# Fetching a step's two normed blocks by two transfers in an encoder layer on eight cores

**Profiler page.** One profiled execution on the slowest core, in us unless ns is written; L12 is line 12 of the kernel. 1 busy time (PEld: TensorE's weight loads), 2 busy tenths in 40 slices (PEclk: granted clock), 3 DMA queues, 4 the chain that ended last, 5 costly groups with the idle time before them and its releaser, 6 DMA issues. The chain is left out here.

```text
span 2336.6 us, 59307 instructions; the slowest of 8 cores (2311.5 to 2336.6 us)
## 1 busy us (share of the span) xinstructions
PE 2061.1 (88%) x16682; PEld 1294.2 (55%) x16682; DVE 1458.0 (62%) x3998; ACT 1335.6 (57%) x3120; POOL 900.0 (39%) x1790
## 2 busy tenths in 40 slices
PE   3247999889999999899999999898789999999998
PEld 2123666567666666666666666666444555555444
DVE  4426877676876877877776787684354444444464
ACT  6524877677777677777777777678452111111164
POOL 1225555555555555555555555452100000000036
PEclk9998999999999999999999999999899999999999
DMA  8643447436526436535544544543861322322013
GB/s 279 217 107 96 88 86 117 84 71 123 98 74 127 95 77 126 99 78 116 105 83 99 103 92 92 101 92 46 129 162 29 46 37 32 44 39 32 1 45 127
DMA packets 203694, 215.63 MB, mean 92 GB/s; under 512 B 78896, under 2 KB 139696, under 8 KB 203248
## 3 DMA queue, kind: packets, MB, share of 16 engines
q0 software_dynamic: 114000, 82.26, 25.6%
q1 hardware_dynamic: 89376, 129.57, 18.1%
HBM read 248.68 MB, written 36.70 MB: 122 GB/s over the span
## 5 line engine op out<-in xcount | busy, mean ns | idle before, releaser
L624 PE MATMUL psum<-W,hT 128*128 128x512 bf16 (+1 forms) x3200 | 917.7, 377 | 107.1 <-DMA hT<-hT_scr 66.3
L792 ACT ACTIVATE PT<-psum 128x512 bf16<-128x512 f32 x1088 | 628.0, 603 | 108.0 <-PE psum L697 102.5
L723 PE MATMUL psum<-V,PT 128*128 128x129 bf16 x4352 | 429.4, 221 | 43.1 <-ACT PT L792 38.5
L723 PEld LDWEIGHTS psum<-V,PT 128*128 128x128 bf16 x4352 | 324.6, 99 | 225.5 <-issue 83.4
L697 PE MATMUL psum<-QTz,KT 128*128 128x256 bf16 x2176 | 419.2, 275 | 0.0
L624 PEld LDWEIGHTS psum<-W,hT 128*128 128x128 bf16 x3200 | 280.3, 99 | 176.5 <-issue 134.0
L1562 ACT ACTIVATE sgC<-psum 128x436 bf16<-128x436 f32 (+1 forms) x110 | 58.8, 534 | 396.8 <-PE psum L1473 396.8
L697 PEld LDWEIGHTS psum<-QTz,KT 128*128 128x128 bf16 x2176 | 192.2, 98 | 135.5 <-issue 2.6
L1623 DVE TENSOR_TENSOR x<-psum,x 128x1024 f32<-128x1024 f32 x136 | 166.4, 1224 | 90.2 <-PE psum L1487 89.0
L1487 PE MATMUL psum<-Wd,actT 128*128 128x512 bf16 x748 | 180.4, 379 | 4.6 <-DVE x L1623 4.6
L1473 PE MATMUL psum<-mixT,Wu 128*128 128x436 bf16 (+1 forms) x880 | 181.2, 349 | 3.4 <-DVE actT L1616 3.4
(11 more groups left out here) (162 smaller groups left out, 3702.1 us busy)
## 6 DMA issues: line engine op xcount, KB each, us to landing
hT<-hT_scr SPq DMA_DIRECT2D x128, 512.0 KB, 4.3
W<-w_in POOLq DMA_DIRECT2D x32, 512.0 KB, 6.9
KcT<-ckT POOLq DMA_DIRECT2D x64, 256.0 KB, 5.6
Vc<-cvp POOLq DMA_DIRECT2D x64, 256.0 KB, 7.0
xt<-x_own SPq DMA_DIRECT2D x17, 512.0 KB, 5.8
k_own<-kf SPq DMA_DIRECT2D x136, 64.0 KB, 1.7
v_own<-zy SPq DMA_DIRECT2D x136, 64.0 KB, 1.9
xtc<-x_own SPq DMA_DIRECT2D x17, 512.0 KB, 7.8
```

Source lines behind the costliest of these rows:

```text
L624: mm = e.matmul(bank(b, 0, w), lhsT=hT[:, u % HT_SLOTS, 1 if kind == "O" else 0, kt, :], rhs=W[:, h % 2, kt, c0:c0 + w], start=(kt == 0), ...
L723: mm = e.matmul(bank(ob, m * 129, (m + 1) * 129), lhsT=PT[:, n % 4, k * 256 + m * 128:k * 256 + (m + 1) * 128], rhs=V[:, h % 2, 2 * g + k, ...
L792: e.activation(out=PT[:, n % 4, 0:w], in_=bank(b, 0, w), func=AF.Exp, scale=0.125).then_inc(exp_done, 1)
```

**Timings so far.**

| what | value |
|---|---|
| median of the runs (lowest to highest) | 2343.48 us (2343.33 to 2343.94) |
| the profiled execution's own time | 2338.14 us |
| its span on the slowest core (core 3) | 2336.6 us |
| spans of all cores | 2311.5 to 2336.6 us |
| PE, DVE, ACT, POOL busy, share of the span | 88%, 62%, 57%, 39% |
| normed blocks: issues, KB each, median time to landing | 128 of 512 KB, 4.3 us; 8 of 256 KB, 3.8 us |

**Task.**

```python
h = rmsnorm(x, g_norm)
z = h @ w_in                        # q, k, v of attention; q, k, v, gate of retention; two branch gates
qa = rmsnorm(qa, g_qn); ka = rmsnorm(ka, g_kn)
qr = rotary(qr, pos);   kr = rotary(kr, pos) * R_DK ** -0.5
o_a = diff_out(diff_attn_prompt(qa, ka, va, lam), ...)     # chunk-causal, two softmax maps per head
o_r = ret_out(retention_prompt(qr, kr, vr), ...)           # chunkwise recurrent
x = x + (sigmoid(gate_a) * o_a + sigmoid(gate_r) * o_r) @ w_o
x = x + (silu(rmsnorm(x) @ w_ff_gate) * (rmsnorm(x) @ w_ff_up)) @ w_ff_down
x = x + sigmoid(rmsnorm(x) @ w_ple_gate) * (p @ w_ple)
# the same for x_sample, whose attention also reads a cache of 2048 frames and whose retention starts from a state
# outputs: y, and the new normed keys, values and retention states
```

**Patch.** The fetch of a step's blocks becomes two transfers with semaphores of their own, one for the own block and one for the other. In the iteration of step u SyncE first writes the keys of step u-1, then asks for the other block of step u+2 as soon as O of step u is done, and after the state transfers of t = 3 asks for the own block of step u+2 as soon as Y of step u is done; then come the values of step u. The keys of the last step are written after the loop. On TensorE, O waits for the other block's count and X for the own block's, which `fetch_counts` works out. At the start the blocks of steps 0 and 1 are asked for as before, each as two transfers, the other block first.

```diff
--- before.py
+++ after.py
@@ -239,6 +239,13 @@
     return 50 * h + 3 * t + "OXY".index(kind)
 
 
+def fetch_counts(first):
+
+    return {(other, u): sum(1 for v in range(u % HT_SLOTS, u + 1, HT_SLOTS) if v >= first and not (other and v % NOWN == SAMP))
+            for other in (False, True) for u in range(NSTEP)}
+
+
+FETCHED = fetch_counts(0)
 GA_RING, R_RING, Q_RING = 12, 11, 11
 SCALE_RING = 7
 
@@ -517,7 +524,7 @@
         "consts_in", "lprod", "lred", "lex", "ldif", "lam", "gains", "pads_set", "ov_set")
     mrow_in, tri_in, rot_set = sem("B_mrow_in"), sem("B_tri_in"), sem("B_rot_set")
     w_got, kc_in, vc_in, k_out, v_out = [slots(n, 2) for n in ("w_in", "kc_in", "vc_in", "k_out", "v_out")]
-    ht_in = slots("ht_in", HT_SLOTS)
+    ht_in = [slots("ht_own_in", HT_SLOTS), slots("ht_oth_in", HT_SLOTS)]
     s0_in, ret_s_out, ret_p_out = sems("s0_in", "ret_s_out", "ret_p_out")
     proj_filled, proj_drained, x_filled, x_drained, S_done, AT_done = sems("proj_filled", "proj_drained", "x_filled", "x_drained", "S", "AT")
     s_filled, exp_done, pv_done, oa_drained = sems("s_filled", "exp", "pv", "oa_drained")
@@ -566,16 +573,19 @@
     with nc.Block() as block:
         def sync_engine(e):
             q = Need(e)
-            def fetch_hT(u):
-                h, t = divmod(u, NOWN)
-                n = 2 if t < SAMP else 1
-                if u >= HT_SLOTS:
-                    q.wait_ge(proj_filled, fill_no("Y", *divmod(u - HT_SLOTS, NOWN)) + 1)
-                e.dma_start(out=hT[:, u % HT_SLOTS, 0:n, :, :], in_=hT_scr[2 * t:2 * t + n].rearrange("b p (k c) -> p b k c", k=8)).then_inc(
-                    ht_in[u % HT_SLOTS], 16)
+            def fetch_hT(u, j):
+
+                t = u % NOWN
+                if u < NSTEP and (j == 0 or t < SAMP):
+                    if u >= HT_SLOTS:
+                        v = u - HT_SLOTS if j == 0 or (u - HT_SLOTS) % NOWN < SAMP else u - HT_SLOTS - 1
+                        q.wait_ge(proj_filled, fill_no("O" if j else "Y", *divmod(v, NOWN)) + 1)
+                    e.dma_start(out=hT[:, u % HT_SLOTS, j, :, :], in_=hT_scr[2 * t + j].rearrange("p (k c) -> p k c", k=8)).then_inc(
+                        ht_in[j][u % HT_SLOTS], 16)
 
             for u in range(HT_SLOTS):
-                fetch_hT(u)
+                for j in (1, 0):
+                    fetch_hT(u, j)
             for dst, src in [(cosT[:, :, :, :], c_cos), (sinT[:, :, :, :, :], c_sin), (dec[:, :, :], c_dec), (cat[:, :, :], c_cat),
                              (rdec[:, :, :], c_rdec), (chn[:, :, :], c_chn), (ov[:, :], c_ov), (smask[:, :], c_smask),
                              (gsubs[:, :], bc_rows(g_sub.tensor, 0, 128)), (grns[:, :], bc_rows(g_rn.tensor, 0, NH * 128)),
@@ -583,11 +593,17 @@
                 e.dma_start(out=dst, in_=src).then_inc(consts_in, 16)
             for j in range(3):
                 e.dma_start(out=G[:, j, :], in_=bc_rows((g_k if j else g_q).tensor, 0, 64)).then_inc(consts_in, 16)
+            def write_keys(u):
+                h, t = divmod(u, NOWN)
+                q.wait_ge(kf_done, u + 1)
+                e.dma_start(out=k_own[t * 128:(t + 1) * 128, h * 128:(h + 1) * 128], in_=kf[:, u % 2, :]).then_inc(k_out[u % 2], 16)
+
             for u in range(NSTEP):
                 h, t = divmod(u, NOWN)
                 tok = slice(t * 128, (t + 1) * 128)
-                if 1 <= u < NSTEP - HT_SLOTS + 1:
-                    fetch_hT(u + HT_SLOTS - 1)
+                if u:
+                    write_keys(u - 1)
+                fetch_hT(u + HT_SLOTS, 1)
                 if t == 3 and h:
                     q.wait_ge(x_drained, SHARED["MS", h - 1])
                     e.dma_start(out=ret_s[h - 1], in_=s0h[:, :, :].rearrange("d s e -> d (s e)")).then_inc(ret_s_out, 16)
@@ -596,10 +612,10 @@
                 if t == 3:
                     q.wait_ge(ret_s_out, 16 * h)
                     e.dma_start(out=s0h[:, :, :], in_=sr[h].rearrange("d (s e) -> d s e", s=4)).then_inc(s0_in, 16)
-                q.wait_ge(kf_done, u + 1)
-                e.dma_start(out=k_own[tok, h * 128:(h + 1) * 128], in_=kf[:, u % 2, :]).then_inc(k_out[u % 2], 16)
+                fetch_hT(u + HT_SLOTS, 0)
                 q.wait_ge(proj_drained, fill_no("Y", h, t) + 1)
                 e.dma_start(out=v_own[tok, h * 128:(h + 1) * 128], in_=zy[:, u % 2, 0:128]).then_inc(v_out[u % 2], 16)
+            write_keys(NSTEP - 1)
             q.wait_ge(x_drained, SHARED["MS", NH - 1])
             e.dma_start(out=ret_s[NH - 1], in_=s0h[:, :, :].rearrange("d s e -> d (s e)")).then_inc(ret_s_out, 16)
             q.wait_ge(Sf_done, 2 * NH)
@@ -618,7 +634,7 @@
                 b, c0, w = 6 + f % 2, {"O": WO_, "X": WX, "Y": WY}[kind], 448 if kind == "O" else 512
                 if p == 0:
                     q.wait_ge(w_got[h % 2], 64 * (h // 2 + 1))
-                    q.wait_ge(ht_in[u % HT_SLOTS], 16 * (u // HT_SLOTS + 1))
+                    q.wait_ge(ht_in[kind == "O"][u % HT_SLOTS], 16 * FETCHED[kind == "O", u])
                     q.wait_ge(proj_drained, f - 1)
                 for kt in (2 * p, 2 * p + 1):
                     mm = e.matmul(bank(b, 0, w), lhsT=hT[:, u % HT_SLOTS, 1 if kind == "O" else 0, kt, :], rhs=W[:, h % 2, kt, c0:c0 + w],
```

**Predicted.** TensorE's hand-ordered work bounds the kernel, with `hT` fetched late behind the key write. Core 6: 53.7 + 6 - 10 = 50 us gained, so it ends last; profiled 2283.6 plus 5.3 gives 2289 us, range 2268 to 2303.

**Outcome.** New time over old: 0.9741, so faster.

The changed kernel takes 2281.05 us in the median (2279.63 to 2289.11) against 2343.4 for the kernel before, a ratio of 0.9741 (95% interval 0.9718 to 0.9763). 2289 was forecast. The profiled execution took 2280.57 us.

What follows compares the result with a forecast made beforehand.

Steps and rivals of the forecast that it cites:

- the sum for core 3: 66.3 us of block waits removed, plus 9 for clock, less 10 for new waits: 65 us, 2336.6 to 2271.
- The waits for blocks go: TensorE's waits for `hT` in attention, behind SyncE's key write, are removed: 66.3 us on core 3, 53.7 on core 6.
- the new wait on TensorE: X now waits for its own block's count, 136 times; taken as 0, at most 27 us.
- The opening: Before 240 us VectorE sets the pace: 7.2 us a step, 23 us saved over seven steps, the wait itself.
- New waits: After removed waits TensorE waits for softmax weights instead: 10 us taken, between 0 and 22.
- the sign of being right: In the profile after, TensorE's waits for softmax weights rise by no more than 15 us.
- The clock: Woven stretch regains clock lost after waits: 9 us core 3, 6 core 6, at most 13; opening's 0.84 left out.
- The core that ends last: Core 6 gains 50 us, from 2332.2 to 2282, and ends last; the profiled span falls by 54.6.
- The upper bounds: Slow end of the median, 2312 us: core 6 gains 32, with 22 us of new waits and no clock.
- rival 1: TensorE stops at softmax weights or turns instead, opening keeps 9 us a step: 2303 to 2331 us, chance 0.24.
- The clock did not fall with denser work: Rival claim: denser matmuls lower the woven stretch's clock, about 2365 us at 0.93; chance 0.07 with anything like it.
- The fourth rival: Better than forecast: no new waits and the opening at 6.4 us a step, under 2268 us; chance 0.03.

Runs made afterwards that it cites:

- the pair of runs on one chip: The changed kernel, 0.9772, and the kernel before with keys written a step later and one transfer for both blocks, 0.9769, timed on one chip.
- second timing: The changed kernel timed again, nothing altered, against the kernel before on the same chip: ratio 0.9772.

**Why the prediction was right, and where its steps missed.**

The cause and the direction were right, and the size within 8 us. Of the three terms of the sum for core 3, two came to about half of what was measured, with opposite signs, so that the sum is closer than its parts.

**The waits for blocks go: shown.** 66.3 us forecast, no row left. That the key write was the cause is shown by the kernel that moves it alone, with the fetch behind the values (0.9776, at most 6.7 us of waits on a core). The forecast did not separate this from the split: its leads are those of the halves, and the pair, asked for one step ahead, is early enough too. For the new wait on TensorE it put nothing, and the pair of runs on one chip agrees. It held that a half would have 14 us in the woven part, against a landing of at most 8.2, and some 9 in the opening, against 6.3. The longest landing is now 11.0 us (median 3.3), longer than the bound taken from the earlier trace rows; no wait for it is listed. The section of the Trainium skill from which the forecast estimated landings, "DMA: Bandwidth & Descriptors", "Anatomy of one DMA", gives its fit for transfers that GpSimd issues, while SyncE issues these. The estimates of 3.2 us for the pair and 2.6 for a half stand beside medians of 4.3 and 3.3 here.

**The opening: the size came out, in part by luck.** 7.2 us a step forecast, 7.3 measured. The forecast took the saving to be the wait alone. In the seven steps 20.2 us of waits for `hT` went, 7.2 us came back as waits for `knb` and for softmax weights, and TensorE's busy time fell by 8.7 us (52.65 to 43.95, with 294 and 304 records). VectorE is busy for 44.1 of the 51.1 us and TensorE for 43.9, so which of the two is the bound now is not shown. The runs show only that VectorE's order no longer matters once the fetch is out of the ring, and that one wait of the turns takes the place of another.

**New waits: mis-sized.** 10 us forecast, some 19 on core 3: 15 in the woven part, where the bound of 22 held, and 4 in the opening, for which the sum had none. 15.8 are for softmax weights, just over the 15 that were given as the sign of being right.

**The clock: the opening was wrongly left out.** The sum had 9 us for core 3, all in the woven part, and 8.7 came there. It put nothing on the opening, as VectorE sets the pace there, and 12.6 us came from it. There the clock had been 0.84, and slow matmuls do lengthen the ring, since the retention matmuls stand in the chain that VectorE waits for the earlier trace rows. With the new waits nearly as much too low the errors cancel on core 3: 65 forecast, 68.3 in the stage.

**The core that ends last: luck.** Core 6 was forecast at 2282 and took 2279.0: its stage is 51.0 us shorter, 50 forecast, and began 2.2 us sooner. But which core ends last changes from one execution to the next. In the other three of the changed kernel it was core 1, 7 and 1, and in ten executions of the kernel before, beside its second timing, five different cores. A sum over two cores of one profile does not tell it. Most of the 8 us between 2289 and 2281 is the step from the profiled execution to the median: 5.3 us were carried over from before, where now there are 0.5.

**The upper bounds.** 2312, and rival 1's 2303 to 2331, take core 6's gain off the median, though core 6 ended 4.4 us ahead. By the steps of the main sum they are 2307, and 2299 to 2327.

**The rivals.** The wait did change its name in part, as the first rival said, but by less than a third. The clock did not fall with denser work; it rose from 0.99 to 1.00 in the woven part. The rule of the Trainium skill, "TensorE: Matmul & The Clock Gate", Part 1, by which a current limit takes a die to 13/16 under such work, again has the measurement of this execution against it. The fourth rival, under 2268, did not come.

**What to carry to other kernels.**

Where one engine issues writes and reads in a fixed order, as SyncE does here, a read goes out only after the result that a write ahead of it waits for. Look at what the issuing engine waits for by name, and if it is a result that is later than the place the read needs, put that write behind the read: here one write moved by a step gave the whole gain (0.9776, against 0.9741 and 0.9772 for the changed kernel), and splitting the read on top gave nothing that could be told. A cheaper-looking cure, having the write's data ready sooner, removed 50 of the same 66 us on core 3, and about half of that came back there as other idle time (124.2 to 100.9); other items of the in-order lists had moved too. Measure the time, not the row.

**What was not expected of the hardware.**

A short wait can cost more than its length. In the earlier trace rows TensorE stood for 1.97 us and ran the next 3.8 us at a clock of 0.55, with full work to do. Not every such wait does this: one of 1.70 us for VectorE, ten us earlier, lies in a stretch at 1.00 (a row of the timeline, then the stretch):

```profile
766.20 0.39 PE L723 MATMUL psum<-V,PT 128*128 128x129 bf16 x4 [1.70 <-DVE oas L990]
...
762.00:774.00 12.00, 10.29 (x104) 6.85 (x101) 10.26 (x38) 8.52 (x23) 6.41 (x14) 1.00 0.54 86
```

With the waits for blocks gone the same 12287 matmuls of the stage were busy for 21.4 us less on core 3, a third of what these waits had taken. Core 3 is the high end: on cores 1, 5 and 7 it is 8 to 14 us for 47 to 54 us of waits. That these waits are the cause is likely but not isolated, as in the kernel with keys sooner in all steps no wait for `hT` is listed and TensorE on core 3 is still busy for 1318 us in its stage, against 1305 in the changed kernel and 1327 before.
